# Delta stage: ten transfers of factor rows issued from ScalarE's queue instead of SyncE's

## What was changed

The ten `dma_start` of the factor rows leave SyncE's program, where they stood ahead of the first tile's loads, and stand at the head of ScalarE's, ahead of its first wait. Their regions, their order and the semaphore that they raise stay the same; TensorE waits for all ten as before.

```diff
@@ sync
-            for e in range(2):
-                for first, src in ((0, d.ketr), (2 * PAIRS, d.krow)):
-                    for x in range(2):
-                        sp.dma_start(rows[first:first + PAIRS, x::2, e, :],
-                                     src[x * NCH // 2:(x + 1) * NCH // 2, e * PAIRS:(e + 1) * PAIRS].rearrange("n a i -> a n i"))                            .then_inc(rows_in, 16)
-            for e in range(2):
-                sp.dma_start(rows[PAIRS:2 * PAIRS, :, e, :], d.ssqT[e * PAIRS:(e + 1) * PAIRS, :]
-                             .rearrange("a (n i) -> a n i", i=C)).then_inc(rows_in, 16)
             for t in range(BUFS):
                 if t % 2 == 0:
                     load_raw(t // 2)
@@ scalar
+            for y in range(2):
+                for first, src in ((0, d.ketr), (2 * PAIRS, d.krow)):
+                    for x in range(2):
+                        e.dma_start(rows[first:first + PAIRS, x::2, y, :],
+                                     src[x * NCH // 2:(x + 1) * NCH // 2, y * PAIRS:(y + 1) * PAIRS].rearrange("n a i -> a n i"))                            .then_inc(rows_in, 16)
+            for y in range(2):
+                e.dma_start(rows[PAIRS:2 * PAIRS, :, y, :], d.ssqT[y * PAIRS:(y + 1) * PAIRS, :]
+                             .rearrange("a (n i) -> a n i", i=C)).then_inc(rows_in, 16)
             e.wait_ge(g_gt, 2)
             values(0)
             values(1)
```

## The program it belongs to

```python
    def step(s, xs):
        u_c, w_c, qk_c, qd_c, kt_c, gt_c = xs
        v_new = u_c - jnp.einsum('bhld,bhde->bhle', w_c, s)
        o_c = jnp.einsum('bhld,bhde->bhle', qd_c, s) + jnp.einsum('bhij,bhje->bhie', qk_c, v_new)
        s = s * gt_c[..., None, None] + jnp.einsum('bhld,bhle->bhde', kt_c, v_new)
        return s, o_c
...
    o_a, s_new = _gated_delta_blocked(q_a, k_a, v_a, g, beta, s0)
    o_a = rms_norm(o_a, gdn_norm_g).reshape(b, t, W_A) * jax.nn.silu(z_a)
```

## Baseline

| | before |
|---|---|
| median of three runs | 3575.07 us |
| profiled execution, its own time | 3579.74 us |
| its span | 3577.9 us |
| PE, DVE, ACT, POOL busy | 92%, 67%, 42%, 38% of the span |
| DMA over the span | 472.48 MB, 132 GB/s |
| delta stage, first transfer issued | 1701.48 us |
| next stage, first transfer issued | 2025.35 us |

### Profiler output for the unedited kernel

One profiled execution on the slowest core, in us unless ns is written; L12 is line 12 of the kernel. 1 busy time (PEld: TensorE's weight loads), 2 busy tenths in 40 slices (PEclk: granted clock), 3 DMA queues, 4 the chain that ended last, 5 costly groups with the idle time before them and its releaser, 6 DMA issues. The chain is left out here.

```text
span 3577.9 us, 68709 instructions
## 1 busy us (share of the span) xinstructions
PE 3280.1 (92%) x25957; PEld 2777.6 (78%) x25957; DVE 2408.6 (67%) x4610; ACT 1506.8 (42%) x3038; POOL 1349.7 (38%) x1562
## 2 busy tenths in 40 slices
PE   6999999969998999999588577999996999999998
PEld 6999899958886888888477455888885888778887
DVE  7778687746997878681355554766666655666765
ACT  6455455533223323211376423666664222344443
POOL 3222222228896836410377610000001332465654
PEclk9999999979999999999799787999998999999999
DMA  5445344444427462523998544222223534312221
GB/s 175 136 136 148 125 139 134 122 150 140 136 90 207 156 175 82 151 77 115 209 255 245 119 155 148 84 81 75 75 88 129 191 145 150 126 65 95 82 104 64
DMA packets 352557, 472.48 MB, mean 132 GB/s; under 512 B 195219, under 2 KB 234419, under 8 KB 347622
## 3 DMA queue, kind: packets, MB, share of 16 engines
q1 hardware_dynamic: 352230, 468.09, 42.8%
HBM read 293.86 MB, written 176.76 MB: 132 GB/s over the span
## 5 line engine op out<-in xcount | busy, mean ns | idle before, releaser
L88 PE MATMUL b_psP<-b_w_hi,b_xT_hi 128*128 128x512 f32 x1320 | 519.4, 393 | 38.5 <-DVE b_xT_lo L1343 20.2
L89 PE MATMUL b_psP<-b_w_lo,b_xT_hi 128*128 128x512 f32 x1320 | 517.4, 392 | 0.0
L90 PE MATMUL b_psP<-b_w_hi,b_xT_lo 128*128 128x512 f32 x1320 | 517.1, 392 | 0.0
L88 PE MATMUL a_psG<-a_xT_hi,a_w_hi 128*128 128x256 f32 (+1 forms) x1536 | 455.1, 296 | 17.1 <-DVE a_xT_lo L684 14.2
L89 PE MATMUL a_psG<-a_xT_lo,a_w_hi 128*128 128x256 f32 (+1 forms) x1536 | 442.3, 288 | 0.0
L90 PE MATMUL a_psG<-a_xT_hi,a_w_lo 128*128 128x256 f32 (+1 forms) x1536 | 441.7, 288 | 0.0
L88 PE MATMUL h_psM<-h_w_hi,h_c_hi 128*128 128x512 f32 x928 | 371.5, 400 | 38.2 <-DVE h_w_lo L3312 16.5
L89 PE MATMUL h_psM<-h_w_lo,h_c_hi 128*128 128x512 f32 x928 | 366.4, 395 | 0.0
L90 PE MATMUL h_psM<-h_w_hi,h_c_lo 128*128 128x512 f32 x928 | 366.1, 395 | 0.0
L3296 POOL TENSOR_TENSOR h_c_lo<-h_c_lo_whole,h_c_hi 128x512 fp32r<-128x512 f32 x162 | 221.3, 1393 | 325.7 <-ACT h_c_hi L3397 325.7
L88 PEld LDWEIGHTS a_psG<-a_xT_hi,a_w_hi 128*128 128x128 f32 x1536 | 297.2, 193 | 39.0 <-DVE a_xT_lo L684 17.7
(11 more groups left out here) (380 smaller groups left out, 7081.4 us busy)
## 6 DMA issues: line engine op xcount, KB each, us to landing
rows_b<-b_rows SPq DMA_DIRECT2D x165, 256.0 KB, 2.2
b_x_full<-xT SPq DMA_DIRECT2D x78, 512.0 KB, 4.3
qkvB<-a_act SPq DMA_DIRECT2D x16, 1536.0 KB, 5.3
d_conv_T<-qkvB SPq DMA_DIRECT2D x16, 1536.0 KB, 9.7
xT<-a_x_full SPq DMA_DIRECT2D x33, 512.0 KB, 5.4
out<-h_rows SPq DMA_DIRECT2D x33, 512.0 KB, 2.7
a_x<-in_x_prompt SPq DMA_DIRECT2D x32, 512.0 KB, 4.6
a_x_full<-in_xT_p SPq DMA_DIRECT2D x32, 512.0 KB, 5.5
```

Source lines behind the costliest of these rows:

```text
L88: nc.tensor.matmul(out, x_hi, w_hi, start=first, stop=False)
L89: nc.tensor.matmul(out, x_hi, w_lo, start=False, stop=False)
L90: return nc.tensor.matmul(out, x_lo, w_hi, start=False, stop=last)
```

## A guess before measuring

The prediction took the delta stage's later tiles as paced by transfers; a late recurrence start against earlier tile arrivals summed to between 5 us earlier and 3 us later, taken as 2 us earlier: 3573 us, range 3565 to 3584.

## Timing with the edit

Slower: a run takes 0.66% more time than it did.

The kernel after takes 3604.63 us (median of four runs, 3600.29 to 3605.05) against 3578.27 us for the kernel before in the same comparison: ratio 1.0066, 95% interval 1.0048 to 1.0084. It is slower by 17 to 30 us. The forecast was 3573 us, with a range of 3565 to 3584.

The account below looks back on a forecast made before the run.

Parts of the forecast that it names:

- The rows were to land 5 us late: Head of delta stage: factor rows, sharing DMA engines with 1536 KB of conv_T, land about 5 us later, near 1724.
- Row transfers ride on few engines: Row transfers at the stage's head: each writes four partitions; 31.4% DMA share read as four or five of sixteen engines.
- The first tile was to come 0 to 4 us earlier: Stage head: tile transfers issued about 8.7 us earlier still wait on the rows' engines, so first tile gains 0 to 4 us.
- A late start was to be given back in part: Later tiles of the delta stage: recurrence starting 4 to 5 us late uses up part of their transfer waits.
- the waits of the later tiles: Delta stage after 1732: GpSimd waits 11.3 us for UQ, since transfers pace the later tiles.
- the forecast start: TensorE's recurrence: transposes end near 1731, start near 1734, 4 to 5 us late.
- ScalarE's issuing was to be free: Stage head: ScalarE has no compute before 1730.8, so issuing the row transfers there costs nothing.
- The sentence on the other side: Shared DMA engines: row packets alternate with larger tile packets, rows land 20 to 30 us late, about 3590 us; slower 0.14.

## Review

### Why the prediction was wrong

The forecast was 3573 us, within 0.3% of the kernel before, with a range of 3565 to 3584; measured was a ratio of 1.0066, 3604.63 against 3578.27 us. (Each comparison below has its own measurement of the kernel before.)

**Main cause.** With the tile loads issued at the same time from SyncE's queue, the ten transfers of factor rows were complete 56.4 us after the stage's first instruction instead of 17.9, and the recurrence, which cannot start without them, began 64.6 us into the stage instead of 28.1. With SyncE's tile loads held back until the rows had landed, and everything else as in the changed kernel, the rows landed after 14.8 us and the kernel took 3574.19 us against 3576.59 before (ratio 0.999, interval 0.9977 to 1.0002). With the tile loads left as in the change and the same bytes of rows in 304 packets instead of 1576, they landed after 24.7 us and the time was 3578.03 against 3581.12 us (ratio 0.9994, interval 0.9981 to 1.0007); that kernel leaves out putting the factors where they belong in the buffer, with the same amount of work. So it takes both: a long tile queue on the same engines, and rows in 256-byte packets.

**The rows were to land 5 us late; it was 38.5 us.** This is the step that failed. The prediction counted the conv_T load of 1536 KB as what the rows would share with. But SyncE issues six tiles ahead, 10752 KB, without waiting for anything that the rows release, so as long as rows remain there is almost always a next tile packet to take turns with. From 1711 to 1740 us the rows moved 643 packets while the tile loads moved 3409; if these spread over sixteen engines and the rows over four, as their share of the DMA time suggests, that is 643 against 852 on the engines that carry both, near one for one. One such pair brings 256 bytes of rows and 1.9 KB of tiles. With row transfers of two partitions it was 423 against 3823 / 8 = 478 in the same window, and while the 12 KB pieces of conv_T were passing, the two engines moved 13 row packets in 5 us beside 17 of these long ones. By the end the change had moved 1576 row packets, so 394 on each of four engines, and 5904 of SyncE's queue (the tile loads and two small loads of constants), so 369 on each of sixteen: taking turns one for one, the rows could be complete only when the six tiles nearly were.

The Trainium skill, in "DMA: Bandwidth & Descriptors", section "Queues, rings and completion order", says that each DMA engine goes round-robin between the queues it has work for, a packet at a time, and that a packet usually gathers some 9 to 17 descriptors (orders for one piece each). The round-robin agrees with the trace. Turns of a dozen pieces do not: beside the 12 KB pieces, which take about 0.78 us each, every single microsecond had two to four row packets on the two engines, where turns of a dozen would bring a dozen at once and then none for some 9 us (12 times 0.78, an estimate). Here a turn is one piece.

**Row transfers ride on few engines: held.** The prediction read four or five engines from a share of 31.4% with rows alone in flight. With two partitions to a transfer instead of four, that share was 11.5%, close to two sixteenths. Besides the 1536 pieces either kernel moved 40 packets of 4 bytes on this queue, four for each of ten transfers and two for each of twenty, so that four engines and not five is the likely reading. The Trainium skill says in the same "DMA: Bandwidth & Descriptors", section "Why a DMA increments its semaphore by 16 and not by 1", that a transfer from such a queue uses the largest number of engines up to 16 that divides the slowest dimension of both sides, here four and then two; the 40 small packets and the 11.5% agree with this, and 31.4% is nearer to five sixteenths than to four. But this is a side cause: halving the engines moved the landing from 56.4 to 60.9 us and left the time at a ratio of 1.0058 (interval 1.0038 to 1.0078), which overlaps the changed kernel's.

**The first tile was to come 0 to 4 us earlier; it came 10.7 us earlier** (17.4 us into the stage instead of 28.2). The prediction held that the shared engines have the same total to do, so tiles would gain little. The total is the same, but the order is not: the tiles now pass the rows. This gain was worth nothing, because TensorE does not begin with the first tile before the rows are in.

**A late start was to be given back in part: held, and more than was priced.** The prediction put the waits of the later tiles at 11.3 us. The recurrence started 36.4 us later and took 20.7 us less (291.7 to 271.0 us), since all six tiles were in when it began. The difference of 15.7 us is the growth of the stage in the profiled executions. With only two tiles beside the rows the start was 9.0 us late and the time was 3573.77 against 3576.59 us: in that form such a delay cost nothing. A small slip stands in the forecast start: from the landing of the rows to the recurrence it took 8.2 us (1760.91 to 1769.07), so rows at 1724 would have meant a start near 1732 and not 1734. This does not bear on the miss.

**ScalarE's issuing was to be free: held in effect.** It took 32 us (1704.5 to 1736.5) where SyncE had needed 8.7, but ScalarE's first computation waits for TensorE until 1770 anyway. The tile loads make the issues long: with these held back the same ten took 9.3 us. The last issue ended 24.5 us before the first use of the rows (1736.45 and 1760.91), so the issuing was not what the rows waited for at the end.

The sentence on the other side had the mechanism, row packets alternating one by one with far larger tile packets, but priced it at 20 to 30 us of landing and 3590 us and gave slower a chance of only 14%. The counts to size it could be had: 1536 pieces of 256 bytes over four engines are 384 each, and SyncE's loads turned out to be 369 packets for each engine, so that one-for-one turns last through all six tiles.

What stays open: the median time grew by 26.4 us (interval 17 to 30) and the profiled execution by 20.5, of which 15.7 in the stage; the remaining microseconds are not placed. Rows spread over all sixteen engines in short pieces were not tried, so the share of the small number of engines in the delay is bounded only from one side.

### What to carry to other kernels

Here a small transfer that everything waits for was protected by standing ahead of the bulk loads in the same queue; moved to another queue it got only its turns, and with short pieces these were few bytes each. Before moving such a transfer, count its packets per DMA engine and the bulk packets that will be queued beside them, not its bytes. If the issues have to move, hold the bulk loads back until the small ones have landed, or make their pieces long: here both brought the time back to that of the kernel before. The long pieces were tried only without the factors where they belong; a kernel that uses them needs a layout in which the long runs are right at both ends, and that was not built.

### What the runs showed of the hardware

- Rows of 256-byte packets moved at 155 packets per us alone on SyncE's queue and at 156 alone on ScalarE's (778 from 1707 to 1712 us, tile loads held back); on ScalarE's queue beside a full queue of 1.9 KB packets they moved at 22.
- Two queues took turns piece by piece on the engines they shared: beside 12 KB pieces, two engines moved 13 row packets in 5 us against 17 of the long ones.
- With rows alone in flight, transfers of four partitions kept 31% of the DMA engines' time busy, transfers of two partitions 11.5%.
- The time of an issue is not a constant: two ssqT issues took 2.44 us on SyncE's queue ahead of the tile loads, 3.47 us on ScalarE's with the tile loads held back, 8.63 us with two tiles queued by SyncE, and 18.54 us with six. In the third case the other engine issued nothing meanwhile; a queue that has no room would fit this, but no run shows the room.
- Holding the tile loads back cost nothing measurable: their first issue came 14.7 us into the stage (1717.11 less 1702.39) instead of 9.5 in the kernel before (1711.02 less 1701.48), and the time was 3574.19 against 3576.59 us.
- A second issuing queue brought no bandwidth: 221 GB/s from 1711 to 1720 us against 199 before, and 231 against 240 from 1740 to 1750. The Trainium skill's rule in "DMA: Bandwidth & Descriptors", section "Issuing engines are not separate DMA queues", that transfers run on the same sixteen engines and interleave whichever engine started them, agrees.
